# Moving the output-gate projection of a hybrid decoder layer behind the last memory head, and storing the input weights' bf16 copies at their first use

### Which function is being tuned?

```python
h = rms_norm(x, norm_mix[l])
proj = h @ w_in[l]                                     # 3088 columns
qa, ka, va, qg, kg, vg, glr, rg = jnp.split(proj, offsets, axis=-1)
o_a = moba_attention(qa, ka, va, rp_table)             # heads of 64
log_a = jax.nn.log_sigmoid((glr @ w_gate_up[l] + b_gate[l]).astype(jnp.float32)) / G_GATE_NORM
o_g = gla_chunked(qg, kg, vg, log_a)
o_g = rms_norm(o_g, g_norm[l]).reshape(B, T, G_WIDTH) * jax.nn.silu(rg)
x = x + jnp.concatenate([o_a, o_g], axis=-1) @ w_out[l]
h = rms_norm(x, norm_xattn[l])
m = rms_norm(mem, norm_mem[l])
qx = h @ w_xq[l]
kx, vx = jnp.split(m @ w_xkv[l], 2, axis=-1)
p = jax.nn.softmax(qx . kx * X_HEAD_DIM ** -0.5)       # 4 heads, 256 keys
x = x + (p . vx) @ w_xo[l]
h = rms_norm(x, norm_mlp[l])
x = x + jnp.square(jax.nn.relu(h @ w_up[l])) @ w_down[l]
return rms_norm(x, norm_final)
```

### Which lines change?

The four `rp` blocks of step i leave the end of the input projection. In `cross`, the first of them stands ahead of the sums `xl` of the last memory head, in place of a slot of weight (2, 1), and the other three come after `xl`, each followed by a slot of weight (0.5, 0). Step 0, which has no `cross`, keeps them where they were. The slab of w_in that they read is therefore asked for after the two memory-key slabs. All six w_in slabs are stored as bf16 copies at their first use (step 0); before, three were stored at the second use (step 1) and three at the third (step 2). Some small loads and the preloads of the last x tiles move to other jobs.

```diff
--- before.py
+++ after.py
@@ -124,7 +124,7 @@
         if name in ("wk", "vw"):
             self.slabs.append((key, row, False))
             return n
-        at = row % 2 + (1 if name == "w_in" else 0)
+        at = 0 if name == "w_in" else row % 2
         self.slabs.append((key, row if uses > at else -1, uses == at))
         if uses == at:
             self.fresh.add(n)
@@ -243,9 +243,15 @@
             P.release(P.jobs[-1].b, ("vg.act" if t % 2 == 0 else "vg.dve", 2 * i + t // 2 + 1))
             between()
             slot()
+        if i == 0:
+            for _ in project_gates(i):
+                pass
+
+    def project_gates(i):
         w = P.slab("w_in", 2576)
         for cb in range(4):
-            P.add("rp", bank=P.pool(), frees=("rp.act",), w=w, c=cb, **a)
+            P.add("rp", bank=P.pool(), frees=("rp.act",), w=w, c=cb, s=i // NG, g=i % NG)
+            yield
 
     def attention(i):
 
@@ -390,7 +396,8 @@
                 P.known.setdefault(("wk", (s, hp)), len(P.known))
                 P.known.setdefault(("vw", (s, hp)), len(P.known))
 
-    def cross(ci, slot, late):
+    def cross(ci, slot, late, gates):
+
 
         b = dict(s=ci // NG, g=ci % NG)
         w = P.slab("wk", (b["s"], 0))
@@ -415,10 +422,12 @@
                 if h + 1 == 2:
                     w = P.slab("wk", (b["s"], 1))
                 xs(h + 1)
-            else:
+            elif next(gates, True):
                 slot(2, 1)
             P.add("xl", bank=P.pool(), frees=("xln.act",), h=h, **b)
             slot(1, 1)
+        for _ in gates:
+            slot(0.5, 0)
 
     def residual(kind, ws, ci, gain):
         b = dict(s=ci // NG, g=ci % NG)
@@ -536,9 +545,6 @@
 
         if i < ngrp:
             project_rest(i, between, (lambda: f.slot(1, 0)) if ci < 0 else (lambda: f.slot(0.5, 0)))
-        if i == ngrp - 1:
-            for t in range(3):
-                P.add("xpre", t=t, at=P.x_last)
         if ci < 0:
             def next_norm(k):
                 if k % 2 == 1 and k < 8:
@@ -549,7 +555,10 @@
             memory_products(f.slot, next_norm)
             f.end_attention()
             continue
-        cross(ci, f.slot, bool(waits))
+        cross(ci, f.slot, bool(waits), project_gates(i) if i < ngrp else iter(()))
+        if i == ngrp - 1:
+            for t in range(3):
+                P.add("xpre", t=t, at=P.x_last)
         f.settle()
         ws = (P.slab("vw", (ci // NG, 0)), P.slab("vw", (ci // NG, 1)))
         for t in residual("xo", ws, ci, 2):
@@ -1260,10 +1269,10 @@
                         e.wait_ge(S["out%d" % j.t], 16 * gi)
                     t0 = j.g * G + j.t * 128
                     e.dma_start(out=x1[:, j.t, :], in_=x_d[j.s, t0:t0 + 128, :]).then_inc(S["x1_%d" % j.t], 16)
-                elif j.kind == "kp" and j.n == 0:
+                elif j.kind == "kp" and j.n == 1:
                     e.dma_start(out=t5b[:].rearrange("p a b -> p (a b)"), in_=t5_d).then_inc(S["t5in"], 16)
-                elif j.kind == "rp" and j.n == 0:
-                    e.wait_ge(S["rp.pe"], 1)
+                elif j.kind == "lr" and j.n == 1:
+                    e.wait_ge(S["lr.pe"], 2)
                     e.dma_start(out=gfin[:], in_=gfin_d).then_inc(S["gfin"], 16)
                 elif j.kind == "keepwk":
                     e.wait_ge(S["wk.act"], 8 * (j.c + 1))
```

### Where does the old version spend its time?

One profiled execution on the slowest core, in us unless ns is written; L12 is line 12 of the kernel. 1 busy time (PEld: TensorE's weight loads), 2 busy tenths in 40 slices (PEclk: granted clock), 3 DMA queues, 4 the chain that ended last, 5 costly groups with the idle time before them and its releaser, 6 DMA issues.

```text
span 2230.6 us, 35995 instructions; the slowest of 8 cores (2214.4 to 2230.6 us)
## 1 busy us (share of the span) xinstructions
PE 2045.6 (92%) x10576; PEld 983.6 (44%) x10784; DVE 1112.1 (50%) x2103; ACT 1030.4 (46%) x2197; POOL 150.1 (7%) x247
## 2 busy tenths in 40 slices
PE   5877889989999999999899998999999999999898
PEld 2433344444444444444444444444454444444443
DVE  4465345553554635446366535556355544445434
ACT  3453254434555456554443444444555436554312
POOL 2000001000000000000000000000000000000000
PEclk9899999999999999999999999999999999999999
DMA  9879859998487632336234632336233352334343
GB/s 191 146 143 209 167 94 183 185 220 214 104 202 188 207 131 87 123 107 227 102 124 151 216 134 99 129 123 219 95 113 138 137 189 90 131 112 144 114 151 114
DMA packets 98243, 331.91 MB, mean 149 GB/s; under 512 B 7480, under 2 KB 57032, under 8 KB 70544
## 3 DMA queue, kind: packets, MB, share of 16 engines
q0 software_dynamic: 78544, 243.62, 42.8%
q1 hardware_dynamic: 19520, 85.98, 11.3%
HBM read 331.75 MB, written 50.33 MB: 171 GB/s over the span
## 4 chain that ended last, share of the span: by engine, by line
PE 73%; DMA 9%; DVE 6%; ACT 6%; issue 6%; ACTq 0%; SPq 0%; DVEq 0%; POOLq 0%
PE pbank L882 18%; PE pbank L874 17%; PE pbank L717 8%; PE pbank L755 4%; PE pbank L845 4%; PE pbank L853 4%; PE pbank L765 4%; PE pbank L866 4%; PE pbank L721 4%; DMA sb_wsl<-w_in 2%; DMA wcopy<-sb_VA 2%; PE pbank L711 2%; DMA sb_wsl<-w_up 1%; DVE sb_hAC L1081 1%; DMA sb_wsl<-w_out 1%
## 5 line engine op out<-in xcount | busy, mean ns | idle before, releaser
L953 ACT ACTIVATE sb_PT<-pbank 128x512 bf16<-128x512 f32 (+3 forms) x640 | 327.9, 534 | 418.1 <-DVE pbank L1135 337.0
L874 PE MATMUL pbank<-sb_hAC,sb_wsl 128*128 128x512 bf16 (+2 forms) x2077 | 447.7, 360 | 15.0 <-DVE sb_hAC L1081 6.6
L874 PEld LDWEIGHTS pbank<-sb_hAC,sb_wsl 128*128 128x128 bf16 x2112 | 196.7, 98 | 225.5 <-issue 22.9
L882 PE MATMUL pbank<-sb_wsl,sb_big 128*128 128x512 bf16 x1124 | 268.5, 381 | 11.3 <-DVE sb_big L1234 5.4
L1222 DVE SCALAR_TENSOR_TENSOR sb_x<-pbank,sb_stat,sb_x 128x512 f32<-128x512 f32 x256 | 191.2, 748 | 164.5 <-PE pbank L882 162.3
L1234 DVE TENSOR_TENSOR sb_big<-sb_rtmp 128x512 bf16<-128x512 bf16 x256 | 108.7, 425 | 302.6 <-ACT sb_rtmp L1026 302.2
L1026 ACT ACTIVATE sb_rtmp<-pbank 128x512 bf16<-128x512 f32 x256 | 152.1, 597 | 176.4 <-PE pbank L874 168.2
L755 PE MATMUL pbank<-sb_QTx,sb_KTx 73*128 73x512 bf16 (+3 forms) x640 | 224.4, 352 | 4.4 <-ACT sb_rlx L1019 1.5
L765 PE MATMUL pbank<-sb_PT,sb_VA 128*128 128x512 bf16 (+3 forms) x603 | 209.9, 350 | 10.8 <-ACT sb_PT L953 10.5
L882 PE MATMUL pbank<-sb_kmT,sb_big 128*128 128x512 bf16 x876 | 206.2, 380 | 1.2
L717 PE MATMUL pbank<-sb_hAC,sb_wsl 128*128 128x512 bf16 x781 | 183.4, 389 | 20.6 <-DMA sb_wsl<-w_in 17.5
(11 more groups left out here) (161 smaller groups left out, 2274.6 us busy)
## 6 DMA issues: line engine op xcount, KB each, us to landing
sb_wsl<-wcopy POOLq DMA_DIRECT2D x139, 1024.0 KB, 5.3
sb_kmT<-wcopy POOLq DMA_DIRECT2D x43, 1024.0 KB, 5.4
wcopy<-sb_wsl SPq DMA_DIRECT2D x18, 1024.0 KB, 8.0
out<-sb_x SPq DMA_DIRECT2D x32, 512.0 KB, 6.6
sb_x<-x SPq DMA_DIRECT2D x28, 512.0 KB, 9.1
sb_xt<-x SPq DMA_DIRECT2D x27, 512.0 KB, 6.0
sb_wsl<-w_in POOLq DMA_DIRECT2D x13, 1024.0 KB, 22.5
sb_wsl<-w_up POOLq DMA_DIRECT2D x12, 1024.0 KB, 16.3
```

The costliest lines, as they stand in the source:

```text
L874: i = e.matmul(bank[:, c0:c1], wk[:, k, cb * 128:(cb + 1) * 128], hAC[:, HC, k, c0:c1], start=k == 0, stop=k == 7)
L882: i = e.matmul(bank[:, :], big[:, k, tsl], wk[:, k, :], start=k == 0, stop=k == 7)
L953: e.activation(PT[:, j.n % 4, j.c:512], bank[:, j.c:512], AF.Exp).then_inc(S["ex.act"], 1)
```

### How long did it take before?

| what | value |
|---|---|
| time, median of 3 runs | 2232.2 us (2227.76 to 2536.06) |
| profiled execution: time, span of its slowest core | 2232.19 us, 2230.6 us |
| TensorE matmul (PE) busy | 2045.6 us (92%) |
| ScalarE (ACT), VectorE (DVE) busy | 1030.4 us (46%), 1112.1 us (50%) |
| DMA share by fortieths of the span, the first ten | 9 8 7 9 8 5 9 9 8 8 (tenths) |
| PE busy in the same ten | 5 8 7 7 8 8 9 9 9 8 (tenths) |
| granted TensorE clock, mean of this core | 0.977 |
| PE waits from 560 us on, first xo matmuls for the scaled weights `sb_big` | 11.6 us in 10 waits |
| the same, 0 to 560 us | 4.7 us in 1 wait |

### What did the forecast say?

Past the opening PE was taken to bound the kernel (92% busy), with DMA engines 50 to 90% busy in the first quarter; 2232 - 3 (copies) - 13 (gates) = 2216 us, range 2194 to 2243 us.

### What happened to the run time?

About level: a run takes 0.3% more time than it did.

The changed kernel took 2235.69 us (median of ten executions; before, in the same comparison, 2230.38 us); the ratio is 1.003, with a 95% interval of 1.0018 to 1.0042: some 7 us slower. In some executions of a kernel the cores of a die show a lower granted clock and take longer; the ratios leave these out, and of the kernel with the copies alone only the two other executions and cores 4 to 7 of its profile are used. The profiled execution took 2234.06 us, and its slowest core's span is 2232.5 us, of 2223.2 to 2232.5 us over the cores (before 2214.4 to 2230.6 us).

The account below looks back on a forecast made before the run.

Parts of the forecast that it names:

- 13 us from the gates: Ahead of xo, seven steps: rp blocks fill PE's waits, 2 us a step kept after table loads, 13 us faster.
- 3 us from the copies: Steps 0 to 2: copies read and six stores lost in steps 1 and 2, stores added to step 0; net 3 us faster.
- The filling: Ahead of xo: four rp blocks, some 7 us of matmul, fill PE's waits in seven steps, estimated 5 us a step.
- a row that I misread: First eight xo matmuls: 3.78 us where eight take about 1.7 us, read as PE standing for the scaled weights.
- the netting: Ahead of attention's exponentials: two to three table-load pairs a step, before one, 3 to 5 us more ScalarE work; 2 us kept.
- The other way out that I had priced: Table loads cost attention 1 us a step beyond the filling; stores hold step 0's buffers 20 us, 12 back: 2247 us.
- 15 us back and 12 us paid: Steps 1 and 2 give back 15 us through copies and lost stores; six stores moved into step 0 add 12 us.
- the longest, 9.6 us: PE's longest wait, 9.6 us, placed in step 0 and left out of the waits counted for steps 1 and 2.
- the 8 us of waits for w_in that I counted: Steps 1 and 2: PE waits about 8 us for w_in, besides 8.5 us for w_out queued behind it.

### Why was the prediction wrong?

The change moved the output gates' projection in front of and behind the last memory head's sums, and stored the copies of w_in earlier. I forecast 2216 us, 16 us faster: 13 us from the gates and 3 us from the copies. It took 2235.7 us, 0.3% slower.

- **The main cause.** ScalarE takes the gates' blocks with Silu, and in the new place these alternate with the exponentials and logarithms of attention; each change loads a table, 1.283 us. Table loads rose from 17 to 47, 38.5 us more, in a stretch where ScalarE has no time to spare (1.4 us of idle time ahead of 38 of them, against 24.9 us ahead of 15 before), and attention's matmuls wait for it. With Silu replaced by a plain copy of the same length, so that the order stays and the loads go, the changed kernel took 0.9801 (0.9785 to 0.9817) of the time before, and its seven steps fell from 1812.6 to 1767.3 us: 45 us for 44 loads. In the old place 14 loads cost 6 us by the same measure (1808.6 to 1802.5 us). The loads' cost thus grew by 39 us.
- **The filling came out at the size forecast, in part by luck.** I put the time that PE stands ahead of the cross-attention's output projection (xo) at 5 us a step. Without Silu in both orders, the new order is 1802.5 - 1767.3 = 35.2 us shorter over seven steps, 5.0 us each, the shift of work told below and the earlier copies included. But it is a mean of 1.0 to 8.8 us, least in steps 3 and 7, and I took it partly from a row that I misread: where the first eight xo matmuls took 3.78 us, PE did not stand for the scaled weights, it ran without a pause at a granted clock of 0.50, the lower level, after 2.7 us of waits for exponentials. Real waits for the scaled weights there came to 16.3 us over the steps; the rest of the filling, which was not taken apart, lies in other waits and in the clock.
- **The step that failed** is the netting: "two to three pairs of loads, 3 to 5 us more ScalarE work, I keep 2 us a step". Even as it stands, 5 us less 3 to 5 us leaves 0 to 2 us, and I took the upper end. There were two pairs in one step, three in four steps and four in steps 3 and 7, where attention has most to do and each slot between two gate blocks holds an exponential. The loads' cost grew by 39 us, 5.6 us a step, and ate the whole filling: 35 - 39 = 4 us slower, which is the 1812.6 against 1808.6 us of the steps (the same four sums, and no further check). In the new order the loads' cost was not even: 5.0 to 5.6 us in the steps with two or three pairs, 10.6 and 8.4 us in steps 3 and 7, where the filling was 1.3 and 1.0 us. So step 3 lost 8.4 us and step 7 lost 7.8 us, against 4.2 us gained in step 4. The other way out that I had priced, loads that cost 1 us a step more than the filling saves, comes near the 0.6 us measured.
- **The alternation made 20 of the 45 us, and the place counts too.** With the last three gate blocks in one run, and the slots behind them, the kernel took 0.9935 (0.9914 to 0.9956) of the time before: 28 loads instead of 44 in the seven steps, and 19.6 us less in them. The Trainium skill, in "ScalarE: Activation LUTs", section "Table sets: the hidden batching unit", asks for activation calls to be batched by table set. The ratio just given agrees. But the 28 loads that are left still cost 1793.0 - 1767.3 = 25.7 us, 0.9 us each against 0.4 us each in the old place (6 us for 14), where ScalarE had time to spare.
- **The copies were right in kind, and in size by luck.** I expected 15 us back and 12 us paid. The trace has 13.9 us less waiting for weights where step 1 begins and 14.8 us more in step 0. But the waits are not those that I counted: I had set aside the longest, 9.6 us, as one of step 0, while it stood at step 1's projection and went away; and of the 8 us of waits for w_in that I counted, 4.3 us stood in step 0, where the waits grew. With the copies alone two executions took 2224.3 and 2226.5 us beside 2226.1 us of before: no difference that these runs resolve.
- **A cost that I left out.** The change takes away a slot of weight (2, 1) and gives three of (0.5, 0), so that attention and linear work moves from the cross-attention into the stretch from the end of xo to the end of the next op, which holds the MLP. There the seven steps grew from 1261.0 to 1268.0 us, while the rest of the step shrank by 3 us only. With the weight put back (same 47 loads) that stretch was 1262.0 us and the seven steps took 1808.8 us, as before. So this shift, of about 4 us by the steps, is the size of the small loss that was left, while the table loads decide that the 35 us did not arrive.
- **What stays open.** Of the 7 us, 4 us lie in the seven steps. Another 2.8 us lie in the start, which took 244.6 to 250.9 us over the profiles, and 244.8 to 248.1 us in three kernels that store the copies late; a cost of the early stores of a microsecond or two can't be told from that. Why the filling and the cost of a load differ so much from step to step was not taken apart further.

### What carries over to other kernels?

Before moving work into a gap of the matmul engine, look at the engine that has to drain it: here the gap of 5 us a step was one in which ScalarE was full, and its function set was another. Count set changes in the new order of ScalarE's list, in the step with the densest interleaving and not in the mean one; keep activations of one set together, with the fillers behind the run and not inside it. Before a long row of matmuls is called a wait, look whether the engine paused or ran at a lower granted clock. When a slot of filler weight is dropped, say where its work goes.

### What did the runs show of the hardware?

A table load costs ScalarE 1.283 us, and little more: in the timeline of step 3 load, Silu, load, exponential follow at 831.06, 832.35, 832.97 and 834.26 us, with no gap over 0.02 us. The Trainium skill ("ScalarE: Activation LUTs", section "What ACT_TABLE_LOAD costs") gives the same 1283 ns and adds a drain of about 1380 ns for each switch; this trace shows the first and not the second, and the 45 us that the kernel lost with 44 loads are no more than 1.03 us for each.

The granted TensorE clock tells where the gap had been. Windows from the end of op to the start of xo and over xo (length; busy us of PE, PEld, DVE, ACT, POOL; granted clock; DMA share, GB/s), step 1, the first eight xo matmuls of step 2, and step 3, before:

```profile
250.10:301.20 51.10, 46.81 (x238) 22.08 (x243) 18.17 (x34) 26.01 (x50) 3.94 (x6) 1.00 0.74 172
301.20:328.60 27.40, 21.44 (x102) 9.69 (x104) 14.85 (x25) 13.96 (x33) 0.88 (x1) 0.88 0.29 35
...
574.66:578.44 3.78, 3.77 (x10) 1.18 (x10) 1.64 (x3) 1.86 (x4) 0.00 (x0) 0.50 0.94 151
...
839.50:863.60 24.10, 23.30 (x117) 10.54 (x120) 13.71 (x21) 14.60 (x33) 0.53 (x1) 0.94 0.00 1
```

and after, step 1 and step 3:

```profile
306.10:327.00 20.90, 18.27 (x102) 8.69 (x102) 11.50 (x18) 15.82 (x29) 1.14 (x2) 1.00 0.56 90
...
835.20:864.20 29.00, 23.95 (x117) 10.94 (x118) 12.54 (x19) 19.38 (x36) 0.53 (x1) 0.88 0.08 35
```

Before, PE stood at the first xo matmuls in step 1 (6.0 of the 27.4 us), and the clock over xo was 0.88 (between the levels of 2.4 and 1.2 GHz); filled, it is 1.00 and xo takes 6.5 us less. In step 2 the first eight xo matmuls keep PE busy for 3.77 of their 3.78 us, at 0.50: nothing is waited for, and the lower level doubles their time, which after the change is 1.89 us at 1.00. In step 3 the stalls moved into xo itself, the clock fell from 0.94 to 0.88, and xo takes 4.9 us more.
